# Two score planes with 64-row heads, six split weight tiles, and three low parts moved from GpSimd to VectorE

**Profile.** One profiled execution on the slowest core, in us unless ns is written; L12 is line 12 of the kernel. 1 busy time (PEld: TensorE's weight loads), 2 busy tenths in 40 slices (PEclk: granted clock), 3 DMA queues, 4 the chain that ended last, 5 costly groups with the idle time before them and its releaser, 6 DMA issues. The chain is left out here.

```text
span 650.8 us, 8679 instructions; the slowest of 8 cores (642.3 to 650.8 us)
## 1 busy us (share of the span) xinstructions
PE 597.9 (92%) x3310; PEld 507.6 (78%) x3310; DVE 519.8 (80%) x806; ACT 377.1 (58%) x480; POOL 44.6 (7%) x61
## 2 busy tenths in 40 slices
PE   2999899999999999999999988789788999999995
PEld 1998888889788898898988966577567977887664
DVE  2734997896968968788689689699799868988886
ACT  5645772544444544446445555667587567866675
POOL 2223500100101001001010000000000000000000
PEclk9999999999999999999999989989999989999999
DMA  8810622614316124152251368899999935999991
GB/s 277 281 66 33 197 66 69 183 41 125 104 33 196 57 79 158 32 156 73 65 166 64 106 213 257 268 338 292 308 328 295 309 132 168 312 346 326 325 337 60
DMA packets 33530, 117.80 MB, mean 181 GB/s; under 512 B 4624, under 2 KB 4784, under 8 KB 33488
## 3 DMA queue, kind: packets, MB, share of 16 engines
q1 hardware_dynamic: 31104, 112.74, 54.2%
q0 software_dynamic: 2096, 3.83, 2.1%
q10 hardware_dynamic: 288, 0.68, 0.4%
HBM read 116.55 MB, written 0.52 MB: 180 GB/s over the span
## 5 line engine op out<-in xcount | busy, mean ns | idle before, releaser
L315 PE MATMUL ps<-h_t,w_hi 128*128 128x512 f32 (+1 forms) x608 | 176.9, 376 | 0.0
L293 DVE TENSOR_TENSOR w_lo<-w_raw,w_hi 128x1024 fp32r<-128x1024 f32 x132 | 159.6, 1220 | 17.0 <-ACT w_hi L288 16.0
L288 ACT ACTIVATE w_hi<-w_raw 128x1024 fp32r<-128x1024 f32 x138 | 143.3, 1054 | 34.6 <-DMA w_raw<-wt 20.9
L315 PEld LDWEIGHTS ps<-h_t,w_hi 128*128 128x128 f32 x608 | 110.1, 191 | 21.0
L315 PE MATMUL ps<-h_t,w_lo 128*128 128x512 f32 (+1 forms) x304 | 113.5, 373 | 0.0
L332 PE MATMUL ps<-h_t,w_hi 128*128 128x256 f32 (+2 forms) x384 | 94.3, 319 | 1.4 <-DVE w_lo L293 0.9
L315 PEld LDWEIGHTS ps<-h_t,w_lo 128*128 128x128 f32 x304 | 58.0, 191 | 11.0
L329 PE MATMUL ps<-h_t,w_lo 128*128 128x128 f32 (+2 forms) x384 | 65.0, 251 | 0.0
L332 PEld LDWEIGHTS ps<-h_t,w_hi 128*128 128x128 f32 x384 | 59.7, 191 | 2.6 <-DVE w_lo L293 1.1
L329 PEld LDWEIGHTS ps<-h_t,w_lo 128*128 128x128 f32 x384 | 61.0, 188 | 0.0
L293 DVE TENSOR_TENSOR w_lo<-raw_more,w_hi 128x1024 fp32r<-128x1024 f32 x42 | 50.4, 1221 | 9.8 <-ACT w_hi L288 9.6
(11 more groups left out here) (223 smaller groups left out, 1041.1 us busy)
## 6 DMA issues: line engine op xcount, KB each, us to landing
w_raw<-wt SPq DMA_DIRECT2D x151, 512.0 KB, 5.3
raw_more<-wt SPq DMA_DIRECT2D x52, 512.0 KB, 11.1
xin<-x SPq DMA_DIRECT2D x8, 512.0 KB, 13.8
row<-rows POOLq DMA_DIRECT2D x5, 512.0 KB, 9.7
mem_in<-mem SPq DMA_DIRECT2D x2, 512.0 KB, 12.3
u_acc<-rows POOLq DMA_DIRECT2D x2, 512.0 KB, 10.1
row<-rows ACTq DMA_DIRECT2D x1, 512.0 KB, 7.3
res<-x SPq DMA_DIRECT2D x1, 512.0 KB, 15.3
```

What stands on the lines that cost most here:

```text
L288: act.activation(weights(n)[HI], raw(n), ACT.Copy).then_inc(w_hi_done, 1)
L293: eng.tensor_tensor(lo, raw(n), hi.bitcast(F32), ALU.subtract).then_inc(w_lo_p if by_pool(n) else w_lo_v, 1)
L315: last = pe.matmul(o, w[a][:, kd * P:(kd + 1) * P], moving(i, kd, b), start=(kd == 0 and a == b), stop=(kd == KD - 1 and a == LO))
```

**Starting point.**

| | before |
|---|---|
| time, median of 3 runs | 655.34 us (648.91 to 655.43) |
| profiled execution: its own time | 652.54 us |
| profiled execution: span of its slowest core | 650.8 us (cores 642.3 to 650.8) |
| busy: PE, DVE, ACT, POOL | 597.9, 519.8, 377.1, 44.6 us |
| low part of a tile on DVE (L293), mean | 1220 ns, 132 in the four-deep ring's slots |
| high part of a tile on ACT (L288), mean | 1054 ns |
| DMA | 117.80 MB, mean 181 GB/s |

**Task.**

```python
z = jnp.einsum("btd,de->bte", rms_norm(x, g), w_in)       # q, k, v and the inputs of the other branches
c = jnp.cumsum(log_f, axis=1)                              # 16 heads of 64
s = jnp.einsum("bqhd,bkhd->bhqk", q, k) * Dh ** -0.5
s = jnp.where(causal, s + c[:, :, q0:k_end, None] - c[:, :, None, :k_end], -jnp.inf)
o = jnp.einsum("bhqk,bkhd->bqhd", jax.nn.softmax(s, axis=-1), v)
```

**Change tried.** The two heads of a pair stay in their own 64 rows: the key's high and low planes are one tile `kk` (128 rows, two planes), the query's `qq`, and the bias rows go to `kb` and `qb`. The scores are then four 64-row products for each head and half instead of two, with the two heads in turn. The bias rows are fetched from a small DRAM tensor into which the sums are saved once. The next pair's queries stand ahead of both heads' scores. The split ring has six slots throughout instead of four and then five, and the order of VectorE's work in a pair is shifted to go with it. The low parts of tiles 0, 1 and 2 go from GpSimd to VectorE, behind the scaling of token blocks 1, 2 and 3. The norm's gain lies in `prob` instead of `row`, and several tiles move in memory.

```diff
-RAW, SPLIT = 5, 4
+RAW, SPLIT = 5, 6
 AHEAD = SPLIT - 1
-RAW_MORE, SPLIT_MORE = RAW + 4, SPLIT + 1
+RAW_MORE = RAW + 4
...
 def by_pool(n):
-    if n <= T_PAIR:
-        return n <= T_F or n in (T_C[0], T_A[0], T_PAIR)
-    return False
+    return n in (T_C[0], T_A[0], T_PAIR)
...
-RAW_RING, SPLIT_RING = (RAW, RAW_MORE, T_RAW), (SPLIT, SPLIT_MORE, T_SPLIT)
+RAW_RING, SPLIT_RING = (RAW, RAW_MORE, T_RAW), (SPLIT, SPLIT, 0)
...
+            pool.dma_start(c_rows, c_st.bitcast(F32)).then_inc(c_saved, 16)
...
-            def scores(e, h):
...
-                for i, o in enumerate(halves(psum[2 + h])):
-                    for plane, rows_used in ((STACK, slice(0, P)), (ROWS, slice(0, QK_ROWS))):
-                        pe.matmul(o, qh[h][rows_used, plane, :], kh[h][rows_used, plane, i * HALF:(i + 1) * HALF],
-                                  start=(plane == STACK), stop=(plane == ROWS and i == 0))
-                pe.matmul(psum[2 + h][:, OWN:], ident_r[:, :], mask_r[:, :], start=False, stop=True).then_inc(s_ready, 1)
+            def scores(e):
...
+                pe.wait_ge(ac_ready, e + 1)
+                pe.wait_ge(ab_ready, e + 1)
+                for i in range(2):
+                    c = slice(i * HALF, (i + 1) * HALF)
+                    for a, b in PASSES:
+                        for h in range(2):
+                            pe.matmul(psum[2 + h][:, c], qq[head(h), a, :], kk[head(h), b, c], start=(a == b), stop=False)
+                    for h in range(2):
+                        pe.matmul(psum[2 + h][:, c], qb[head(h), :], kb[head(h), c], start=False, stop=(i == 0))
+                for h in range(2):
+                    pe.matmul(psum[2 + h][:, OWN:], ident_r[:, :], mask_r[:, :], start=False, stop=True).then_inc(s_ready, 1)
...
             for e in range(PAIRS):
-
-                scores(e, 0)
                 if e + 1 < PAIRS:
                     queries(e + 1)
-                scores(e, 1)
+                scores(e)
...
-                for h in range(2):
-                    rounded(act, kh[h][0:DH, STACK, :], psum[0][head(h), :], k_hi)
-
-            def keys_copy(e):
-                for h in range(2):
-                    act.wait_ge(k_hi, 4 * e + h + 1)
-                    rounded(act, kh[h][0:DH, ROWS, :], kh[h][0:DH, STACK, :].bitcast(F32), k_hi)
+                rounded(act, kk[:, HI, :], psum[0][:, :], k_hi)
...
-                for h in range(2):
-                    v.wait_ge(k_hi, 4 * e + 2)
-                    remainder(v, kh[h][DH:P, STACK, :], psum[0][head(h), :], kh[h][0:DH, STACK, :], k_lo)
+                v.wait_ge(k_hi, e + 1)
+                remainder(v, kk[:, LO, :], psum[0][:, :], kk[:, HI, :], k_lo)
...
-                    norm_scale(v, b, xn[:, b % 2, :], xin[:, b, :])
+                    norm_scale(v, b, xn[:, b % 2, :], xin[:, b, :], prob[:, 0, :])
+                if 1 <= b <= 3:
+                    splits.before(b - 1 - AHEAD)
                 if b:
                     v.wait_ge(n_hi, b)
```

More of the change, by code:

```diff
@@ L26 @@
 HI, LO = 0, 1
-STACK, ROWS = 0, 1
 PASSES = ((HI, HI), (HI, LO), (LO, HI))
@@ L38 @@
 PAIRS = NH // 2
-ROW_PAD, ROW_CK, ROW_CQ = DH, DH + 1, DH + 3
-QK_ROWS = DH + 5
+ROW_PAD, ROW_CK, ROW_CQ, ROWS = 0, 1, 3, 5
 KA, KC = 3, 31
@@ L91 @@
 R_MIX, R_GATE_B, R_GATE_C, R_GATE_A, R_MEM, R_X, R_FF, R_OUT = range(8)
-RAW, SPLIT = 5, 4
+RAW, SPLIT = 5, 6
 AHEAD = SPLIT - 1
-RAW_MORE, SPLIT_MORE = RAW + 4, SPLIT + 1
-T_RAW, T_SPLIT = (T_OB // RAW + 1) * RAW, (T_OB // SPLIT + 1) * SPLIT
+RAW_MORE = RAW + 4
+T_RAW = (T_OB // RAW + 1) * RAW
 B_MEM = TB
@@ L159, in build @@
         w_lo = sb("w_lo", [P, SPLIT, T], R32)
-        row = sb("row", [P, D])
         o_t = sb("o_t", [P, KD, 2, P], R32)
@@ L175, in build @@
         rsum = sb("rsum", [P, 2])
-        with ExitStack() as s0:
-            c_st = sb("c_st", [NH, 2, T], R32, scope=s0)
-        gate = [sb(f"gate{g}", [P, D]) for g in range(2)]
         with ExitStack() as s1:
@@ L193, in build @@
             xn2 = sb("xn2", [P, D], scope=s1)
+            with ExitStack() as s6:
+                z_t = sb("z_t", [P, KD, 2, P], R32, scope=s6)
+            with ExitStack() as s7:
+                ff_t = sb("ff_t", [P, 2, 4, 2, P], R32, scope=s7)
             mem_t = sb("mem_t", [P, KD, 2, N_MEM], R32, scope=s1)
         h_t = sb("h_t", [P, KD, 2, T], R32)
+        with ExitStack() as s3:
+            xin = sb("xin", [P, TB, D], scope=s3)
+            xn = sb("xn", [P, 2, D], scope=s3)
+        with ExitStack() as s0:
+            v_t = sb("v_t", [P, T], scope=s0)
+            kk = sb("kk", [P, 2, T], R32, scope=s0)
+        row = sb("row", [P, D])
+        gate = [sb(f"gate{g}", [P, D]) for g in range(2)]
         with ExitStack() as s2:
@@ L202, in build @@
             raw_more = sb("raw_more", [P, RAW_MORE - RAW, T], scope=s2)
-            split_more = sb("split_more", [P, 2, T], R32, scope=s2)
             with ExitStack() as s4:
                 y_t = sb("y_t", [P, KD, 2, P], R32, scope=s4)
-                z_t = sb("z_t", [P, KD, 2, P], R32, scope=s4)
             sil = sb("sil", [P, HALF], scope=s2)
@@ L209, in build @@
             prod = sb("prod", [P, 2, HALF], scope=s2)
[L210 to L215, removed]
+        kb = sb("kb", [P, T], R32)
         vh = sb("vh", [P, 2, TB, P], R32)
-        v_t = sb("v_t", [P, T])
         pt = sb("pt", [P, 2, TB, 2 * P], R32)
-        qh = [sb(f"qh{h}", [P, 2, P], R32) for h in range(2)]
+        qq = sb("qq", [P, 2, P], R32)
+        qb = sb("qb", [P, P], R32)
         prob = sb("prob", [P, 2, T])
+        c_st = pt[0:NH, 0, :, :].rearrange("p j t -> p (j t)").rearrange("p (s t) -> p s t", s=2)
+        c_rows = nc.dram_tensor("c_rows", (NH, 2, T), F32, kind="Internal").ap()
         u_flat = u_acc[:, :, :].rearrange("p k t -> p (k t)")
@@ L243, in build @@
             "s_ready", "m_ready", "e_ready", "r_ready", "p_ready", "t_done", "pt_hi", "pt_lo", "pv_done", "o_hi", "o_lo")
+        c_saved = sem("c_saved")
         conv_even, conv_odd, conv_done = sems("conv_even", "conv_odd", "conv_done")
@@ L281, in weights @@
             i = slot(n, *SPLIT_RING)
-            return (w_hi[:, i, :], w_lo[:, i, :]) if i < SPLIT else (split_more[:, HI, :], split_more[:, LO, :])
+            return w_hi[:, i, :], w_lo[:, i, :]
         def split_hi(act, n):
@@ L399, in norm_rstd, with norm_scale @@
             v.wait_ge(n_rstd, b + 1)
-        def norm_scale(v, b, dst, src):
+        def norm_scale(v, b, dst, src, gain):
             norm_rstd(v, b)
-            v.scalar_tensor_tensor(dst, src, stat[:, 2, b:b + 1], row[:, :], ALU.mult, ALU.mult).then_inc(n_ready, 1)
+            v.scalar_tensor_tensor(dst, src, stat[:, 2, b:b + 1], gain, ALU.mult, ALU.mult).then_inc(n_ready, 1)
         def transposes(pe, ps, src, count, c0=0):
@@ L469, in _ @@
             splits = Splits(split_lo, pool, by_pool)
-            splits.before(T_F - AHEAD)
             def load_row(r, dst=row[:, :], done=row_in):
@@ L475, in _ @@
             pool.wait_ge(n_ready, TB)
-            load_row(R_GATE_B)
-            bias = slice(DH, QK_ROWS)
-            pool.wait_ge(w_lo_p, POOL_TILES[T_F + 1])
+            pool.memset(kb[:, :].bitcast(F32), 0.0).then_inc(bias_rows, 1)
+            pool.memset(qb[:, :].bitcast(F32), 0.0).then_inc(q_rows, 1)
+            pool.wait_ge(bias_rows, 1)
+            pool.wait_ge(q_rows, 1)
             for h in range(2):
[L482 to L486, removed]
@@ L488, in _ @@
-            pool.wait_ge(bias_rows, 2)
-            pool.wait_ge(q_rows, 2)
-            for h in range(2):
-                pool.dma_start(kh[h][ROW_PAD:ROW_PAD + 1, ROWS, :], pad).then_inc(pad_in, 16)
-            splits.before(T_A[0] - AHEAD)
+                bias = slice(h * DH, h * DH + ROWS)
+                pool.memset(kb[bias, :].bitcast(F32), 1.0).then_inc(bias_rows, 1)
+                pool.memset(qb[bias, :].bitcast(F32), -1.0).then_inc(q_rows, 1)
+            pool.wait_ge(bias_rows, 3)
@@ L495, in _ @@
+            pool.wait_ge(q_rows, 3)
+            for h in range(2):
+                first = h * DH + ROW_PAD
+                pool.dma_start(kb[first:first + 1, :], pad).then_inc(pad_in, 16)
+            splits.before(T_PAIR - AHEAD)
+            pool.wait_ge(c_hi, 1)
+            pool.wait_ge(c_lo, 1)
+            pool.dma_start(c_rows, c_st.bitcast(F32)).then_inc(c_saved, 16)
             for e in range(PAIRS):
-                pool.wait_ge(*((s_ready, 2 * e) if e else (c_lo, 1)))
+                pool.wait_ge(*((s_ready, 2 * e) if e else (c_saved, 16)))
@@ L497, in _ @@
                 for h in range(2):
                     n = 2 * e + h
[L499 to L504, removed]
+                    ck, cq = h * DH + ROW_CK, h * DH + ROW_CQ
@@ L506, in _ @@
+                    pool.dma_start(kb[ck:ck + 2, :].bitcast(F32),
+                                   c_rows[n:n + 1, :, :]).then_inc(rows_in, 16)
+                    pool.dma_start(qb[cq:cq + 2, :].bitcast(F32),
```

(64 more changed lines are left out.)

**Estimate beforehand.** The prediction took TensorE to bound the head pairs (busy 29.25 of 30 us). Its terms, pairs 7, 60 to 80 us 3, tail 2, less 2 at the start, gave 10 us off: 645 us, range 635 to 656.

**After the run.** Run time went down by 1.0%.

| | before | changed |
|---|---|---|
| time, median of 20 runs each | 655.4 us | 647.95 us |
| ratio to before | | 0.9897, 95% interval 0.9871 to 0.9924 |
| profiled execution: its own time | 652.54 us | 652.26 us |
| span of core 4 in it | 650.8 us | 641.0 us |

The account below looks back on a forecast made before the run.

Parts of the forecast that it names:

- The pairs, "7 us off": Head pairs: queries ahead of both heads' scores let VectorE's last branch sum finish behind them, ending TensorE's wait; 7 us off.
- Sixteen 64-row products for the price of eight products of 128 and 69 rows: Scores of a pair: the two heads' matmuls, in different rows and banks, run side by side, so this term is zero.
- The other way that the prediction named: Scores of the pairs: 64-row matmuls run one after another, adding 15 us over eight pairs, so the time is 660 us.
- 3 us off: Between 60 and 80 us: deeper ring splits tiles earlier, key's low part is one operation instead of two; 3 us off.
- 2 us on: Start: low parts, 1.22 us each, come ahead of remainders the third and fourth transposes and first key product need; 2 us on.
- The tail, 2 us off for a sixth slot of the ring: Tail: a sixth slot smooths waits but adds no bandwidth; 2 us off.

**Why the prediction was right in size and wrong in its reason.**

**The outcome and its cause.** The change made the kernel 1.0% faster (647.95 us, ratio 0.9897 with 0.9871 to 0.9924). The cause is one that the prediction did not name: in each pair VectorE now takes the sums of the last branch ahead of the sigmoid of the convolution branch and of a tile split, so that the scores find the sum done. That order alone, put into the kernel before, took it from 653.42 to 639.57 us (ratio 0.979); taken out of the changed kernel, it left 660.48 us, 1.1% slower than before. The granted clock adds to both numbers; on cores at 0.97 or more the order alone was worth 8.0 us (643.6 to 635.6 us). TensorE's wait for that sum was 7.2 us in seven pairs before, none was left with the order alone, and 10.2 us came back with it undone.

**The pairs, "7 us off": the size was near, the step behind it wrong.** The prediction said that with the queries ahead of both heads' scores the sum finishes behind them. That step failed. With the queries alone moved ahead the kernel took 655.72 us against 654.91, and TensorE waited 7.5 us for the sum in seven pairs. The second head's scores had stood behind the next pair's queries before as well, and the reorder puts no work of TensorE between the branch and them that was not there. The wait was a matter of VectorE's queue: ahead of the sum stood a reciprocal of 1.15 us and splits of 1.22 us. The change shifts that order too, but I read it as a detail that went with the ring and gave it no term. So it was luck that a term for one reorder came out near what another one saved. The measured saving of the pairs ahead of the last, on core 4, is 5.7 us (9.5 between the output products, less 3.8 in the last pair). With VectorE's order alone the same stretch was 8.8 us shorter than before on core 4, so the rest of the change takes back some 3 us there; by which of its parts was not separated.

**Sixteen 64-row products for the price of eight products of 128 and 69 rows: right.** They took 2.04 us (123.19 to 125.23) where eight took 0.95 us for the first head's four and 1.02 us for the second's. They start as twos, 3 or 4 ns apart, with 0.23 us between the twos, so that two run at a time. The other way that the prediction named, one after another and 660 us, did not come about. With each head's products put together the ratio was 0.9928 instead of 0.9897, intervals overlapping, and the sixteen took 2.17 us; so the order in which the diff issues them is not what this depends on.

**The start, 3 us off less 2 us on: the first wrong, the second right.** The prediction put 2 us on for the low parts of three tiles that VectorE takes over from GpSimd: the first queries came 49.2 us after the first transposes instead of 47.2, and with these parts back on GpSimd 47.3. It took 3 us off between 60 and 80 us, since a deeper ring would let tiles be split earlier; these did not come. TensorE's idle time there went from 2.8 to 2.1 us on core 4, and is now one wait of 2.1 us for VectorE's sum of the convolution branch, since VectorE has the scan over the tokens (4.37 us), two splits (2.32 us) and the low part of the sums (3.06 us) ahead of it. The first output product came 0.9 us later on the mean of six cores at 0.97 or more.

**The tail, 2 us off for a sixth slot of the ring: nothing on balance.** The slots do smooth waits: behind the last output product TensorE waited 6.3 us for split tiles on core 0, and 10.9 us when the ring of four, then five slots was put back into the changed kernel; and the last pair, with its gates, took 27.7 us instead of 31.1, which I had not counted. It is given back at the channel mean behind the last convolution, for which TensorE waits 7.5 us and with the old ring 2.8 us, as VectorE's sum ahead of it comes hardly earlier (47.0 us behind the last mask product of the scores instead of 47.6, means of four cores). From the last output product to the end the changed kernel took 236.8 us instead of 236.1 before (means of six cores); with the old ring it was 232.4 us on the mean of four cores, at a slightly higher clock (0.97 to 1.00 in this stretch, where the six had 0.96 to 0.98).

**The sum.** 10 us were forecast, 7.5 came. The whole change also stays behind its own best part: 0.990 against 0.979 with VectorE's order alone, intervals apart, about 7 us. Some 2.5 us of that show on cores at 0.97 or more in the two profiled executions (mean spans of 638.4 and 635.9 us); the rest goes with cores at a lower clock, below, and what brings those about was not found.

**What to carry to other kernels.**

When a wait is named by its releaser, look at what stood ahead of that releaser in its own engine's queue, not only at what the waiting engine could do in the meantime; here a sigmoid and a tile split moved behind a sum on VectorE were worth 8.0 us on cores at 0.97 or more, while TensorE's order alone was worth nothing. A reorder on the waiting engine hides a wait only if it puts work in front of it that was not in front of it before. A deeper ring shortens the waits for its own tiles, but the engine that waited less may only come earlier to the next wait, for work that the ring does not hasten: look for the wait that grows one stage later, here from 1.9 to 7.5 us.

**What the runs showed of the hardware.**

The granted clock of TensorE differed between cores that do the same work, and in the profiled execution after the change this decides the slowest core. Core 2 (windows: us, busy by engine, PEclk, DMA, GB/s) had 0.97 of full clock at 425 to 430 us with TensorE busy all the time, and then 0.81, but for two short dips, until about 590 us, where it rose again with TensorE as busy as before:

```profile
425.00:430.00 5.00, 5.00 (x26) 4.21 (x25) 4.06 (x5) 3.88 (x6) 0.00 (x0) 0.97 1.00 350
430.00:435.00 5.00, 5.00 (x28) 4.50 (x27) 4.97 (x5) 3.42 (x5) 0.00 (x0) 0.82 1.00 338
...
580.00:590.00 10.00, 10.00 (x42) 8.34 (x41) 8.58 (x9) 7.44 (x9) 0.00 (x0) 0.81 0.97 331
...
600.00:610.00 10.00, 10.00 (x46) 8.10 (x45) 9.42 (x10) 8.30 (x9) 0.00 (x0) 1.00 0.97 324
```

From 452 to 460 us each single microsecond has 0.81. So this is no mean of the two levels of 1.2 and 2.4 GHz (0.50 and 1.00), but a value of its own that lasts. From 450 to 500 us cores 2 and 3 had 0.79 and the other six cores of the same execution 0.97 to 1.00, cores 0 and 1 of the same die among them.

Core 2's tail took 247.5 us against 237.6 on core 4. The cores fell in neighbouring pairs (2 and 3 here); what sets it stays open. In the call in which VectorE's order was timed alone, none of its four runs had a core below 0.98, while each of the seven runs of the kernel before had two to four at 0.938 to 0.947; so of its 13.9 us less, the 8.0 us that cores at 0.97 or more show belong to the order, and the rest goes with the clock. Whether the order itself spares the cores the lower clock was not tested.

The lower level of the two came behind an idle time. On core 4 of the changed kernel TensorE waited 2.14 us for u_pad and worked again from 73.08 us. Two products of 260 columns took 0.45 us at first, two of 256 columns then 0.73 us, and further on 0.45 us again (timeline):

```profile
73.08 0.39 PE L330 MATMUL ps<-h_t,w_hi 128*128 128x260 f32 x1 [2.14 <-DVE u_pad L337]
...
74.41 0.45 PE L330 MATMUL ps<-h_t,w_hi 128*128 128x260 f32 x2
...
75.85 0.73 PE L330 MATMUL ps<-h_t,w_hi 128*128 128x256 f32 x2
...
78.30 0.45 PE L330 MATMUL ps<-h_t,w_hi 128*128 128x256 f32 x2
```

The granted clock was 1.00 from 72 to 74 us, 0.69 from 74 to 76, 0.50 from 76 to 78 and 0.96 from 78 to 80. The page "TensorE: Matmul & The Clock Gate" of the Trainium skill, section "What's actually happening", gives 1.2 and 2.4 GHz as the two states of the clock. The slow stretch of products here agrees with the lower one (0.50, and 0.73 against 0.45 us); core 2's 0.81 agrees with neither.
